# One 2 MB weight unit of the last expert pair, issued as 13 transfers instead of one

## The edit

The even unit of block 4 of w_e2 in the last pair (expert 14) is no longer one transfer of 128 partitions but thirteen: partitions 0 to 31 in one, then twelve of 8 partitions each. Each counts on the unit's semaphore, so the numbers waited for are adapted. Places, bytes and order of the units are the same.

```diff
+        strip_unit = 2 * group_at[2, PAIRS - 1, 4]
+        STRIPS = [(0, 32)] + [(r, r + 8) for r in range(32, P, 8)]
+        strips = lambda u: STRIPS if u == strip_unit else [(0, P)]
-        unit_landings = [sum(1 for v, e in pieces if v <= u and v % LANDINGS == u % LANDINGS) for u in range(len(unit_size))]
+        unit_landings = [sum(len(strips(v)) for v, e in pieces if v <= u and v % LANDINGS == u % LANDINGS) for u in range(len(unit_size))]
...
-                sp.dma_start(arena[:, at:at + n_], src).then_inc(unit_loaded[u % LANDINGS], 16)
+                for r0, r1 in strips(u):
+                    sp.dma_start(arena[r0:r1, at:at + n_], src[r0:r1]).then_inc(unit_loaded[u % LANDINGS], 16)
```

## The computation

```python
def _expert_choice_ffn(x, w_router, w_e1, w_e3, w_e2):
    ...
    aff = jax.nn.softmax((x @ w_router).astype(F32), axis=-1)
    gate, idx = lax.top_k(jnp.swapaxes(aff, 1, 2), cap)          # cap = 64
    xin = jax.vmap(lambda xb, ib: xb[ib])(x, idx)
    hid = jax.nn.silu(jnp.einsum('becd,edf->becf', xin, w_e1)) * jnp.einsum('becd,edf->becf', xin, w_e3)
    y = jnp.einsum('becf,efd->becd', hid, w_e2) * gate[..., None].astype(x.dtype)
    ...
```

## Where the time went without the edit

| | before |
|---|---|
| median of three executions | 2093.16 us (2092.58 to 2097.62) |
| the profiled execution | span 2092.3 us |
| TensorE matmul busy | 1913.1 us, 91% of the span |
| chain that ended last | PE 59%, DMA 29%, DVE 2%, ACT 2% |
| HBM read | 626.98 MB |
| transfers, mean rate from half of the span on | about 427 GB/s |
| idle time of the matmuls of line 1078 ended by a weight transfer | 102.1 us |

### One profiled run, no edit

The page is one execution under the profiler, slowest core; times in us unless marked ns, Lnnn a source line. Parts: engine busy times, 40 slices in busy tenths (PEclk is TensorE's granted clock), DMA queues, the critical chain, the costliest instruction groups (busy, mean ns, idle before and its releaser), DMA issues.

```text
span 2092.3 us, 20357 instructions
## 1 busy us (share of the span) xinstructions
PE 1913.1 (91%) x8502; PEld 954.8 (46%) x8502; DVE 649.0 (31%) x1149; ACT 380.3 (18%) x691; POOL 252.2 (12%) x268
## 2 busy tenths in 40 slices
PE   8989999999999997999798799898898888888897
PEld 4656554466678754343343343343343334334332
DVE  6599747588865442001001001001000000100102
ACT  1434313189810021000000000000000000000001
POOL 1786500065400000000000000000000000000001
PEclk9999999999999998999899999999999999999999
DMA  5631304143332576999999999999999999999995
GB/s 148 135 96 56 115 13 138 47 148 121 121 141 91 202 328 260 425 426 428 427 426 430 427 427 428 427 426 429 430 423 429 428 426 428 428 425 428 428 426 217
DMA packets 93786, 638.17 MB, mean 305 GB/s; under 512 B 21580, under 2 KB 35328, under 8 KB 62464
## 3 DMA queue, kind: packets, MB, share of 16 engines
q1 hardware_dynamic: 81056, 628.99, 74.0%
q10 hardware_dynamic: 12640, 7.89, 1.3%
HBM read 626.98 MB, written 9.88 MB: 304 GB/s over the span
## 4 chain that ended last, share of the span: by engine, by line
PE 59%; DMA 29%; DVE 2%; ACT 2%; issue 0%; SPq 0%; DVEq 0%
PE ps L1078 58%; DMA arena<-in_w_e 29%; ACT arena L730 1%; ACT L730 0%; PE ps L1189 0%; DVE arena L2191 0%; DVE arena L2148 0%; PE ps L1590 0%; SPq L531 0%; PE ps L1252 0%; PE ps L1306 0%; DVE arena L2185 0%; DVE arena L2092 0%; DVE arena L2094 0%; PE ps L1443 0%
## 5 line engine op out<-in xcount | busy, mean ns | idle before, releaser
L1078 PE MATMUL ps<-arena 128*64 128x512 f32 (+8 forms) x7968 | 1849.9, 515 | 144.4 <-DMA arena<-in_w_e 102.1
L1078 PEld LDWEIGHTS ps<-arena 128*64 128x64 f32 (+2 forms) x7968 | 893.7, 163 | 1077.7 <-issue 957.4
L730 ACT ACTIVATE arena<-ps 128x512 f32<-128x512 f32 (+6 forms) x288 | 155.8, 573 | 1591.2 <-PE ps L1078 903.8
L2157 DVE TENSOR_TENSOR arena<-arena,ps 128x512 f32<-128x512 f32 (+1 forms) x48 | 30.2, 643 | 575.3 <-PE ps L1078 575.3
L722 POOL TENSOR_TENSOR arena<-arena 128x1024 f32<-128x1024 f32 x3 | 7.0, 2349 | 1360.3 <-ACT arena L730 1360.3
L2166 DVE TENSOR_TENSOR arena<-arena,ps 128x512 f32<-128x512 f32 x48 | 33.1, 690 | 334.5 <-PE ps L1078 334.5
L730 ACT ACTIVATE arena<-arena 128x128 f32<-128x128 f32 (+10 forms) x261 | 117.7, 509 | 73.3 <-DVE arena L2116 19.1
L730 ACT ACT_TABLE_LOAD x74 | 94.9, 1283 | 25.5 <-issue 23.8
L1870 DVE SCALAR_TENSOR_TENSOR arena<-arena 128x512 f32<-128x512 f32 x80 | 63.5, 794 | 2.8
L2148 DVE TENSOR_TENSOR arena<-arena 128x512 f32<-128x512 f32 x8 | 5.5, 693 | 180.6 <-PE ps L1590 180.5
L682 POOL TENSOR_TENSOR arena<-arena 128x768 f32<-128x768 f32 x16 | 28.5, 1779 | 179.4 <-PE ps L1252 128.4
(11 more groups left out here) (206 smaller groups left out, 702.5 us busy)
## 6 DMA issues: line engine op xcount, KB each, us to landing
arena<-in_w_e SPq DMA_DIRECT2D x112, 2816.0 KB, 29.2
arena<-in_w_e SPq DMA_DIRECT2D x80, 2048.0 KB, 27.7
arena<-in_w_e SPq DMA_DIRECT2D x32, 1408.0 KB, 11.7
arena<-in_w_in SPq DMA_DIRECT2D x9, 2048.0 KB, 8.6
arena<-in_w_e SPq DMA_DIRECT2D x16, 1024.0 KB, 30.4
arena<-cumulative_scratch SPq DMA_DIRECT2D x16, 768.0 KB, 4.9
arena<-in_w_in SPq DMA_DIRECT2D x5, 1536.0 KB, 6.5
arena<-in_w_out_ssd SPq DMA_DIRECT2D x4, 1536.0 KB, 7.1
```

The costliest lines, as they stand in the source:

```text
L730: return act.activation(out, in_, func, **kw)
L1078: return pe.matmul(out, lhsT, rhs, start=a, stop=z)
L2157: tt(o, o, ps[:, i, 0:w], ALU.mult).then_inc(s.hid_ready, 1)
```

## On the chip

Slower: a run takes 0.86% more time than it did.

With the change the kernel took 2113.26 us (median of four, 2112.51 to 2113.93) against 2095.39 us for the kernel before beside it: a ratio of 1.0086, with a 95% interval of 1.0074 to 1.0097. That is 18 us slower, and outside the range that was given. The profiled execution has a span of 2111.6 us, against 2092.3.

A forecast was written before the change was run, and what follows sets the result against it. The prediction took the expert pairs to be bound in turn by the weight stream and TensorE's products. Its terms summed to 0 to 0.4 us less, so no change: 2093.0 us, range 2090 to 2097.

The forecast's parts named there:

- the price of the small transfers: In the split unit: eight engines get 14 rows of 16 KB instead of 8, about 3.7 us more, others 3.7 us less.
- no wait of block 3, 4 or 5 was on the path: In the last down product: block 4 lands 1.5 us before use, block 5 by about 2066 against about 2069.5.
- The prediction's own count: After block 2's wait: 92 instructions at 0.22 us need 20.4 to 22.9 of 22.93 us; some tenths are waits.
- the last stretch: TensorE's 92 instructions in 22.93 us, after the last weight wait in the last pair's down product, up to 2073.12 us.
- the stream ends unevenly: At the end of the weight stream: about half of the engines are done near 2058 us, the others near 2066.
- evening out: Small transfers on the early half of engines bring the stream's end near 2062 us; TensorE gains only some tenths.
- the issues would be hidden: In the weight queue: twelve more issues at 0.33 us delay later units by 4 us, inside a queue 32.69 us deep.
- The rival in the prediction: Twelve small transfers each cost a microsecond; block 4 lands at 2069, some 6 us late: 2099 us; slower got chance 0.08.

## Review

### Why the prediction was wrong

The forecast was 2093.0 us, no change; measured were 2113.26 us.

**The main cause.** The pieces of the split unit are handed to engines that do not write those partitions in a transfer of 128, and while that goes on all transfer engines take about twice as long per packet (16 KB mostly in 1.1 to 1.3 us instead of 0.62). The stream falls from 425 to 205 to 265 GB/s for some 30 us, blocks 3 and 4 of the last down product come late, and TensorE waits for them, 3.91 and 8.71 us, and runs part of the products at a lower granted clock behind the waits (0.82 from 2065 to 2070, 0.61 from 2080 to 2085). The number that shows the cause: half of the unit, eight rows for each of eight engines, read from the same addresses, left the kernel at 2094.54 us when they were written to partitions 0 to 63, and took it to 2107.20 us when written to 64 to 127.

**The step that failed** is the price of the small transfers. The prediction gave their engines 14 rows instead of 8 at the stream's usual 0.62 us a row, 3.7 us more on those engines and less on the others, and so at most 2 us on the end of the stream. The row itself became 1.1 to 1.3 us, and it did so on all engines, for untouched transfers too. That eight engines would carry the twelve small transfers was right, by the 96 extra small packets. But the load on eight engines is not what costs: with six pieces of 16 partitions, which load all engines alike, the kernel took 2111.56 us, and with four pieces of 32 partitions 2107.79 us. Between these and the change's 2113.26 us some 2 and 5 us are left for the uneven load and the number of pieces; the 2 are inside the intervals, and the runs do not part the two causes.

**That no wait of block 3, 4 or 5 was on the path: right.** With the thirteen transfers cut down to 64 bytes a partition, beside one full transfer for the rest, the kernel took 2095.46 us against 2095.68, and with half of the unit left out and the rest in its usual places 2094.54 against 2095.38. Even less to load gained nothing. The prediction's own count did not show it, though: at 0.22 us for each of the 92 instructions of the last stretch, 2.5 of 22.93 us would be waits and not some tenths. The trace has the answer: twelve of them, ahead of block 3, take 5.40 us, 0.45 each, and 12 at 0.45 with 80 at 0.22 are 23.0 us.

**That the stream ends unevenly, some engines near 2058 us and the others near 2066: right,** but the eight engines that carry small transfers are not one of the two groups. In the run with half of the unit in its usual places, six of them begin their rows between 2041.9 and 2044.0 us and two at 2049.7 and 2049.9. The stream there ends at 72, 52 and 33 GB/s (slices of 1.25 us), where one engine is worth 27 GB/s (16 KB in 0.62 us); in the kernel before, 210 GB/s, the worth of eight engines, were still moved up to 2065 us. What evening out there was to be had was smaller than thought, and useless anyway.

```profile
GB/s 419 433 419 433 419 433 419 419 433 419 419 433 446 400 446 419 446 393 374 334 367 308 249 177 85 72 52 33 0 0 0 0 0 0 0 0 0 0 0 0
```

**That the issues would be hidden: right.** The last 18 issues of weights take 11.20 us after the change and end at 2034.6 us; before, the last 6 take 11.18 us and end at 2036.0. They wait for places in the ring, and the twelve more fit in between. The transfer engines were busy from there on until the last units.

```profile
2023.38 11.20 SPq L535 DMA_DIRECT2D arena<-in_w_e  x18
```

**The rival in the prediction,** that each small transfer costs a microsecond of its own, named the right side, but a third of the size (2099 us, 6 us more, where 18 were measured) and the wrong mechanism: cut down to 64 bytes a partition, the same transfers cost nothing.

What stays open is how a few misplaced writes come to slow engines that write their own partitions. Two engines sharing one way into SBUF would explain only that these two are slow. But with half of the unit written to the other places, the late pair of its eight engines was enough: from 2056.25 to 2065 us all 67 packets of 16 KB that started, and all 68 of 8 KB, took about twice their usual time.

### What to carry to other kernels

When a load is to be cut into pieces on a busy queue, try first to cut it along the bytes of each partition and to keep all 128 partitions in every piece: the one piece that was cut so here (all but 64 bytes of each partition) ran at 0.61 us a packet. No run here cuts a whole unit into such pieces. A piece of 8, 16 or 32 partitions can load through other engines than the full transfer does, and one such 2 MB unit slowed a whole stream for 30 us. Where engines are busy in the profile and the GB/s beside them fall to half, look at where the transfers write before counting transfers or bytes.

### What the runs showed of the hardware that was not expected

- The slowdown is common to all engines. With half of the unit written to the other places, 248 packets of 16 KB took over 0.8 us, with a median of 1.28, though that piece has only 64. Two engines with misplaced rows were enough for it: while only they had any, every packet that started was slow.
- It does not depend on whether the eight rows are neighbours: 2113.26 us side by side, 2114.46 us four apart, 2113.52 and 2113.03 us with only one side four apart. By the Trainium skill ("SBUF — State Buffer", section "Door 1: The DMA port swizzle") eight neighbours reach two of sixteen ports and eight that lie four apart eight ports; the runs show no difference of that kind.
- A packet of 16 KB took 0.62 us almost everywhere in the kernel before (all but four of the last 90 us), to within 0.01 us, so a slow stretch is easily seen in packet times.
- The engines of one queue drift apart: for the same half unit, of eight engines six began between 2041.9 and 2044.0 us and two near 2049.8, 6 to 8 us behind.
- Twelve extra transfers with completion packets on a full queue, with hardly any bytes, moved the kernel by less than its measurement is uncertain (ratio 0.9992 to 1.0011).
